# Turning the attention heads for the output projection: TensorE transposes replaced by DMA transposes issued by SP

### What does this kernel compute?

```python
def reference(...):
    n = rmsnorm(h, g_mix[l])
    q1, q2, k1, k2, v, u = split(n @ w_in)                # 4 heads, 64 wide queries and keys, 128 wide values
    a = diff_attention(q1, q2, k1, k2, v, lam)            # softmax(s1) - lam * softmax(s2), times v
    a = (rmsnorm(a, subln_gain[l]) * (1.0 - lam_init)).reshape(B, L, 512)
    p = multiscale_pool(u, pool_w[l], pool_scale[l])      # B, L, 512
    mix = jnp.concatenate([a, p], axis=-1)
    h = h + jnp.einsum('blm,md->bld', mix, w_o[l])        # D = 1024, L = 4112
    h = h + expert_choice_moe(rmsnorm(h, g_ffn[l]), router_w[l], w_gate[l], w_up[l], w_down[l])
    return rmsnorm(h, g_final)[:, N_META:]
```

### What was edited?

For the 32 row tiles of 128 tokens the TensorE transposes, the PSUM bank they used and the VectorE copy are gone. SP issues one DMA transpose for each of them, from `an` to `aT`: for both tiles of a chunk in the first two steps after the chunk's last head is normalised. The whole pipeline of a chunk's first tile behind it ("o", "h1", "hT" and so on) moves three steps later; the second tile's stays where it was. The last tile, of 16 rows, keeps the old way. The semaphores of the lambda computation are merged into one, with the same order.

```diff
@@ plan_attn
             n, b = 2 * c + qs, done[ci] + 20 * qs
+            if c < 16:
+                at(done[ci] + qs, "aD", n)
+                b += 0 if qs else 3
+            else:
+                at(b, "aT", n)
+                at(b + 1, "aTe", n)
             at(b - 8, "xr", n)
-            at(b, "aT", n)
-            at(b + 1, "aTe", n)
             for q in range(4):
                 at(b + 2 + q, "o", n, 0, q)
                 at(b + 6 + q, "o", n, 1, q)
@@ sp_attn
+            def turned_o(n):
+                i = tnum[n]
+                return S(f"td{i % 2}"), 16 * (0 + i // 2 + 1)
+
...
+                        elif st[0] == "aD":
+                            n = st[1]
+                            k, ci = tnum[n], chunk_of(n)
+                            sp.wait_ge(S("anw"), 4 * ci + 4)
+                            if k >= 2:
+                                sp.wait_ge(S("xuse"), after("o", torder[k - 2], 1))
+                            sp.dma_start_transpose(out=aT[k % 2][:, :, 0:128], in_=an[ci % 2][0:128, n % 2, :, :].rearrange("p h n -> p (h n)")).then_inc(S(f"td{k % 2}"), 16)
@@ pe_attn, "o"
-                            if q == 0:
+                            if q == 0 and n < 32:
+                                pe.wait_ge(S("xev"), k - 1)
+                                if half == 0:
+                                    pe.wait_ge(*turned_o(n))
+                            elif q == 0:
                                 pe.wait_ge(S("xev"), max(k - 1, after("aT", n)))
@@ dve_attn, "nw"
                                 if h == 0 and ci >= 2:
-                                    v.wait_ge(S("xuse"), after("aT", 2 * ORDER[ci - 2] + nqs(ORDER[ci - 2]) - 1))
+                                    v.wait_ge(*turned_o(2 * ORDER[ci - 2] + 1))
```

More of the change, by code:

```diff
@@ L412, in act_proj @@
                     elif kind == "L" and i == 1:
-                        act.wait_ge(S("lam2"), 1)
-                        act.activation(out=lam2[:], in_=lam2[:], func=AF.Exp).then_inc(S("lame"), 1)
+                        act.wait_ge(S("lam"), 2)
+                        act.activation(out=lam2[:], in_=lam2[:], func=AF.Exp).then_inc(S("lam"), 1)
                     elif kind in "KQ":
@@ L465, in dve_proj @@
                         lam4 = K["lam_rep"][:].rearrange("p (i w k) -> p i w k", i=2, w=2)
-                        v.tensor_tensor(out=lamt[:], in0=lam4[:, :, 0, :], in1=lam4[:, :, 1, :], op=ALU.mult).then_inc(S("lamt"), 1)
-                        v.wait_ge(S("lamt"), 1)
-                        v.tensor_reduce(out=lam2[:], in_=lamt[:], axis=AX.X, op=ALU.add).then_inc(S("lam2"), 1)
+                        v.tensor_tensor(out=lamt[:], in0=lam4[:, :, 0, :], in1=lam4[:, :, 1, :], op=ALU.mult).then_inc(S("lam"), 1)
+                        v.wait_ge(S("lam"), 1)
+                        v.tensor_reduce(out=lam2[:], in_=lamt[:], axis=AX.X, op=ALU.add).then_inc(S("lam"), 1)
                         v.tensor_scalar(out=gcol8[:], in0=K["subln_col"][:], scalar1=1.0 - LAM_INIT, scalar2=None, op0=ALU.mult)
@@ L473, in dve_proj @@
                     elif kind == "L":
-                        v.wait_ge(S("lame"), 1)
-                        v.tensor_tensor(out=neglam[:], in0=lam2[:, 1:2], in1=lam2[:, 0:1], op=ALU.subtract).then_inc(S("nl"), 1)
-                        v.wait_ge(S("nl"), 1)
+                        v.wait_ge(S("lam"), 3)
+                        v.tensor_tensor(out=neglam[:], in0=lam2[:, 1:2], in1=lam2[:, 0:1], op=ALU.subtract).then_inc(S("lam"), 1)
+                        v.wait_ge(S("lam"), 4)
                         v.tensor_scalar(out=neglam[:], in0=neglam[:], scalar1=-LAM_INIT, scalar2=None, op0=ALU.add)
```

### Where does the old version spend its time?

One profiled execution on the slowest core, in us unless ns is written; L12 is line 12 of the kernel. 1 busy time (PEld: TensorE's weight loads), 2 busy tenths in 40 slices (PEclk: granted clock), 3 DMA queues, 4 the chain that ended last, 5 costly groups with the idle time before them and its releaser, 6 DMA issues.

```text
span 3363.6 us, 74884 instructions; the slowest of 8 cores (3311.0 to 3363.6 us)
## 1 busy us (share of the span) xinstructions
PE 3098.1 (92%) x27443; PEld 2098.3 (62%) x27443; DVE 1517.3 (45%) x3255; ACT 1435.0 (43%) x2080; POOL 494.5 (15%) x608
## 2 busy tenths in 40 slices
PE   7997898899988884499999999999999999999997
PEld 3554555555555552468668767767866866866774
DVE  4434555556556555434334433433433433433335
ACT  4444777777767753123223222223222322322225
POOL 2000111111111111002101211201211210211122
PEclk9998999999999986699999999999999999999999
DMA  7334767566656666399899889999989998988987
GB/s 237 94 94 110 121 122 123 122 131 128 128 117 128 122 126 203 118 300 268 277 290 296 288 269 311 263 277 308 278 276 300 278 295 273 299 283 274 313 267 255
DMA packets 215268, 737.15 MB, mean 219 GB/s; under 512 B 89913, under 2 KB 106713, under 8 KB 161088
## 3 DMA queue, kind: packets, MB, share of 16 engines
q1 hardware_dynamic: 189504, 599.90, 54.8%
q0 software_dynamic: 25408, 132.44, 22.2%
HBM read 708.80 MB, written 145.56 MB: 254 GB/s over the span
## 4 chain that ended last, share of the span: by engine, by line
PE 56%; DVE 2%; issue 1%; another core or an unknown queue 1%; ACT 1%; DMA 0%; POOL 0%; DVEq 0%; SPq 0%; ACTq 0%; POOLq 0%
PE ps_m L1178 37%; PE ps_m L1208 17%; PE ps_m L1250 1%; DVE sb_hidT L1274 1%; PE ps_m L1225 1%; PE ps_m L1115 0%; PE ps_m L1132 0%; ACT sb_xg L1500 0%; DVE sb_thr L1279 0%; ACT sb_sg L1473 0%; DMA sb_xg<-n2d,sb_idxi 0%; DVE sb_ssx L1277 0%; DVE sb_hidT L1353 0%; POOL out L1624 0%
## 5 line engine op out<-in xcount | busy, mean ns | idle before, releaser
L1178 PE MATMUL ps_m<-sb_xgT,sb_ring 128*128 128x257 bf16 x11264 | 1270.0, 276 | 32.8 <-DMA sb_xgT<-sb_xg 15.2
L1178 PEld LDWEIGHTS ps_m<-sb_xgT,sb_ring 128*128 128x128 bf16 x11264 | 1104.8, 98 | 191.5 <-issue 41.2
L744 ACT ACTIVATE sb_PT<-ps_sc 128x1024 bf16<-128x1024 f32 (+2 forms) x658 | 605.7, 957 | 149.8 <-PE ps_sc L639 146.3
L1473 ACT ACTIVATE sb_sg<-ps_m 128x257 f32<-128x257 f32 x704 | 269.9, 386 | 871.5 <-PE ps_m L1178 806.6
L1353 DVE TENSOR_TENSOR sb_hidT<-sb_sg,ps_m 128x257 bf16<-128x257 f32 x704 | 297.6, 424 | 712.9 <-ACT sb_sg L1473 671.3
L1208 PE MATMUL ps_m<-sb_ring,sb_hidT 128*128 128x512 bf16 x2640 | 577.5, 379 | 0.0
L1208 PEld LDWEIGHTS ps_m<-sb_ring,sb_hidT 128*128 128x128 bf16 x2640 | 255.8, 98 | 314.0 <-issue 12.7
L1072 DVE CAST sb_ring<-sb_stg 128x2048 bf16<-128x2048 f32 x258 | 314.3, 1228 | 60.5 <-DMA sb_stg<-wexp 60.1
L639 PE MATMUL ps_sc<-sb_qt,sb_KT 64*128 64x256 bf16 (+1 forms) x2952 | 295.0, 276 | 25.0 <-ACT sb_PT L744 11.8
L1070 ACT ACTIVATE sb_ring<-sb_stg 128x2048 bf16<-128x2048 f32 x138 | 262.4, 1905 | 79.2 <-DMA sb_stg<-wexp 79.2
L658 PE MATMUL ps_ab<-sb_VL,sb_PT 128*128 128x129 bf16 (+1 forms) x2882 | 240.9, 226 | 27.6 <-ACT sb_PT L744 14.0
(11 more groups left out here) (249 smaller groups left out, 2317.4 us busy)
## 6 DMA issues: line engine op xcount, KB each, us to landing
sb_stg<-wexp SPq DMA_DIRECT2D x396, 1024.0 KB
wpre<-wexp POOLq DMA_DIRECT2D x132, 512.0 KB, 8.2
sb_ring<-wpre SPq DMA_DIRECT2D x132, 512.0 KB
sb_xt<-hx SPq DMA_DIRECT2D x33, 512.0 KB, 4.1
sb_stgB<-hx SPq DMA_DIRECT2D x32, 512.0 KB, 6.6
acc<-sb_stgB SPq DMA_DIRECT2D x32, 512.0 KB, 3.8
n2d<-sb_n2b SPq DMA_DIRECT2D x32, 256.0 KB, 9.1
out<-sb_stg SPq DMA_DIRECT2D x10, 512.0 KB
```

What stands on the lines that cost most here:

```text
L744: act.activation(out=PT[s % NPT][:, :, 0:w], in_=src[:, :, 0:w], func=AF.Exp, **kw).then_inc(S("exp"), 1)
L1178: t = pe.matmul(pair(e, ui)[k][:, 0:257], lhsT=w[:, cc, fl * 128:(fl + 1) * 128], rhs=xgT[e % 2][:, cc, half * 257:half * 257 + 257], star ...
L1473: act.activation(out=sg[u % 3][:, :], in_=pair(e, u - 44 * e)[0][:, 0:257], func=AF.Silu).then_inc(S("silu"), 1)
```

### What were the times without the change?

| what | value |
|---|---|
| time before, median of 3 runs | 3385.55 us (3362.02 to 3432.06) |
| the profiled execution's own time | 3365.14 us |
| its span, slowest of 8 cores | 3363.6 us (3311.0 to 3363.6) |
| PE (TensorE matmul) busy | 3098.1 us, 92% |
| DVE (VectorE) busy | 1517.3 us, 45% |
| ACT (ScalarE) busy | 1435.0 us, 43% |
| POOL (GpSimd) busy | 494.5 us, 15% |
| granted TensorE clock, mean over the cores | 0.964 to 0.970 |
| DMA | 737.15 MB, mean 219 GB/s |

### What was expected?

The prediction took TensorE to bound the attention stage: 13 us of removed work counted as real, less 5 us for late first tiles, net about 8 us, giving 3,376 us, with a range of 3,345 to 3,410 us.

### Faster or slower?

Change in run time: +1.6%.

| | before | with the change |
|---|---|---|
| time, median | 3378.61 us (3362.02 to 3432.06) | 3422.09 us (3400.2 to 3444.26) |
| ratio, 95% interval | | 1.0162 (1.0106 to 1.0219) |
| span of the profiled run | 3363.6 us | 3420.5 us |
| last exponential of the attention stage, mean of 8 cores | 1264.6 us | 1320.2 us |
| TensorE waiting for `aT` from a DMA, mean of 8 cores | none | 54.0 us (47.6 to 60.4) |

The kernel is 1.6% slower; the interval reaches from 1.1% to 2.2%. In some executions the cores of one die (0 to 3, or 4 to 7) run at a lower granted clock; such runs are left out here, and where few are left the text compares the four cores of the other die.

A forecast was written before the change was run, and what follows sets the result against it.

The forecast's parts named there:

- a gain of 8 us in the attention stage: Attention stage: net of the removed TensorE work and late first tiles, about 8 us less, 0.25%; expert stage unchanged.
- TensorE paces the stage: Attention windows: TensorE busy 88 to 93%, ScalarE 73 to 77%, VectorE about 60%, DMA engines 63 to 70%.
- nearly one for one: Attention stage: what leaves TensorE's stream shortens the stage about equally, as long as nothing new stands in its way.
- The work removed, 13 us real of 19: TensorE, 32 tiles: transposes 13 us and idling for the VectorE copy 6 us; 13 of 19 us real after overlap.
- The margin between a first tile's transpose and its use, put at five steps of 1.4 us, 7 us: 16 first tiles: five steps between issue and use, 1.4 us each (758 steps in about 1,080 us), 7 us.
- A third of the first tiles late by 1 us or so, 5 us in all: 16 first tiles: about a third of their DMA transposes come late by 1 us or so, costing 5 us in all.
- The 4.0 to 9.1 us: Attention stage: time from issue to landing of DMA transfers, with 7.9 us for one of 128 KB.
- The strongest way to the other side: 16 chunks: transposes sharing engines with conversions land after 10 to 11 us; TensorE stands 64 us; about 3,430 us; no own chance.

### Why was the prediction wrong?

I predicted 3,376 us, a gain of 8 us in the attention stage. The kernel took 3422.09 us, and the stage ended 55.6 us later (last exponential, mean of 8 cores).

**Main cause, shown.** The first tile of each chunk waits for its DMA transpose: 54.0 us of TensorE idle a core (15 or 16 waits), none before. With the projection eight steps later that wait was 0.5 us and the time 3357.78 and 3366.56 us, where the kernel before took 3358.35 us (median of nine). With plain copies of the same size at the same places in the same schedule (the heads then stay unturned), the copies of the first tiles landed after 3.8 us, that wait was 4.6 us and the stage ended 6.9 us earlier than before, so the moved steps are not the cause. With the first tiles alone turned by TensorE again the ratio to the kernel before was 0.9963 (0.9922 to 1.0004). The transpose lands 9.0 us after issue (core 6), since GpSimd issues weight conversions 0.5 us after it: with these held back until the transposes had landed, they landed after 2.3 to 5.7 us, and the wait was 0. That was no full cure: the stage still ended some 25 us later than before, in part because VectorE then waited for the held GpSimd (33.8 us in place of 5.5 on core 6).

**TensorE paces the stage: right.** But the step "nearly one for one" was too low: 54.0 us of new idle time less 11.5 us of saved work (below) is 42.5 us, and the end of the stage moved by 55.6 us. The clock, below, goes with the difference.

**The work removed, 13 us real of 19: about right.** With plain copies in place of the transposes the stage's last exponential came 6.9 us earlier than before with 4.6 us of waiting left, so 11.5 us were saved. With only half of the tiles moved it came 9.7 us earlier, more than half of 13, so such a figure from one trace each is uncertain by some us.

**The margin between a first tile's transpose and its use, put at five steps of 1.4 us, 7 us: too large.** 1.4 us is the stage's mean, which holds the projections' matmuls laid between the units. Between the heads' end and the first projection a step takes 0.9 us in three of five cases in the chunk at 681 us, and 1.1 and 1.4 us in the others. Landing less wait gives the true margin: in that chunk the transpose landed 8.6 us after issue and TensorE waited 3.4 us, so it had 5.2 us.

**"A third of the first tiles late by 1 us or so, 5 us in all": this step failed.** Nearly all were late, by 3.4 us on average (54.0 over 16). In the trace of the kernel before a 128 KB load landed after 7.9 us (median), already beyond the 7 us I gave. The 4.0 to 9.1 us that I took for a spread are medians of different transfers, and a fourth in the same view, the store `n2d` of 256 KB, had 11.0 us. I read them as a chance, while the collision is the rule: in 15 of 16 chunks of core 6, the slowest, GpSimd issued a conversion 0.4 to 0.8 us after the transpose. The strongest way to the other side, transposes held up by the conversions on shared DMA engines with TensorE standing 64 us, is what happened (54.0 us), and its chance was misjudged: the time I gave for it lay outside my own range. Its mechanism was right. Its size came near in part by luck: it had the landing at 10 to 11 us and the margin at 7 us, against 9.0 and 5.2 us measured, so two errors of 1 to 2 us nearly cancelled in the difference. The additions were also rough: 8 us off the 3385.55 us of before give 3,378 us and not 3,376, and 64 us of standing less 13 give about 3,437 us and not 3,430. By the Trainium skill, DMA: Bandwidth & Descriptors, section "Issuing engines are not separate DMA queues", transfers of all issuing engines run on the same 16 DMA engines and interleave; the traces agree, with first transposes landing after 2.3 to 4.1 us with no conversion issued beside them and 6.2 to 14.8 us beside conversions.

**Not in the prediction: the clock.** 54.0 us of waiting less 11.5 saved is 42.5, and the stage grew by 55.6. After most of its waits TensorE was granted half speed (1.2 in place of 2.4 GHz) for a while: on core 6 the 4 us behind 12 of the 15 waits had a granted clock of 0.50 to 0.64, and those behind the other three 1.00. Windows around one of the waits:

```profile
core 6: us, PE busy (x) PEld busy (x) DVE busy (x) ACT busy (x) POOL busy (x), PEclk, DMA share, GB/s
860.00:872.00 12.00, 9.33 (x120) 5.75 (x117) 8.18 (x34) 10.66 (x13) 2.88 (x6) 1.00 0.79 111
872.00:876.00 4.00, 0.00 (x0) 0.00 (x1) 0.30 (x4) 0.00 (x0) 1.43 (x3) 0.87 0.76 93
876.00:880.00 4.00, 3.59 (x23) 2.29 (x24) 0.00 (x0) 1.02 (x1) 0.49 (x1) 0.50 1.15 232
880.00:890.00 10.00, 9.67 (x98) 5.37 (x97) 2.48 (x5) 5.96 (x6) 0.00 (x0) 0.91 0.26 54
```

The clock is whole up to 872 us, TensorE then does nothing for 4 us, and the next 4 us run at 0.50. Over 310 to 1250 us every core was granted 0.94 with the change, against 0.96 or 0.97 before and 0.96 to 0.98 with the projection eight steps later, where the waits for `aT` were gone. Core 0 with the change (0.96 before):

```profile
core 0: us, PE busy (x) PEld busy (x) DVE busy (x) ACT busy (x) POOL busy (x), PEclk, DMA share, GB/s
310.00:1250.00 940.00, 803.23 (x9231) 498.37 (x9292) 510.95 (x1429) 664.39 (x719) 142.00 (x302) 0.94 0.62 126
```

0.02 of 940 us is 19 us of full-speed time, enough for the 13 us that are missing. That the clock made all of them is arithmetic and not shown: no run kept the waits and held the clock. By the Trainium skill, TensorE: Matmul & The Clock Gate, Part 1, the throttled clock is the default and activity lifts it; the rows agree, with 0.50 right behind the idle stretch and 0.91 in the 10 us after that.

### What carries over to other kernels?

The 128 KB transfer here was not priced by its size (2.3 us or 9 us) but by what else was in the DMA engines: look for the other queue's issues around the same release, here 0.5 us later in nearly every chunk, before calling a late landing bad luck. Take the margin from the very stretch between issue and use, not from a stage's mean step. When work is moved from the pacing engine to DMA, move first only the part whose use is far off: the 16 second tiles, with 20 steps, never made anyone wait, and moving them alone ended the stage 9.7 us earlier than before (the time ratio, 0.9963, is not clear of 1).

### What did the runs show that I had not expected?

- SP takes 1.2 to 2.2 us to issue a DMA transpose of 128 x 512 bf16, and 0.49 us (median, 0.47 to 1.02) for a plain copy of the same bytes. Of two plain copies issued 0.6 us apart, the first landed after 3.8 us and the second after 9.6 us (means of 16): GpSimd's conversions were issued between the two.
- The DMA engines' mean busy share in the stage (0.62 on core 0 over 310 to 1250 us, before and with the change) said nothing of this: an engine set that is free 38% of the time still held the first transposes to 9.0 us, against 2.3 to 4.1 us with no conversion issued beside them.
- Most of TensorE's waits for `aT` were followed by a stretch at or near half clock: 12 of 15 on core 6. The stage ended 13 us later than the waits less the saved work account for.
